# A hybrid DeltaNet layer on eight cores: two GpSimd operations are put between two substitutions

**Profiler page.** The page is one execution under the profiler, slowest core; times in us unless marked ns, Lnnn a source line. Parts: engine busy times, 40 slices in busy tenths (PEclk is TensorE's granted clock), DMA queues, the critical chain, the costliest instruction groups (busy, mean ns, idle before and its releaser), DMA issues.

```text
span 1131.2 us, 22860 instructions; the slowest of 8 cores (1111.5 to 1131.2 us)
## 1 busy us (share of the span) xinstructions
PE 978.7 (87%) x5445; PEld 639.1 (56%) x5445; DVE 590.1 (52%) x1414; ACT 586.5 (52%) x1122; POOL 576.7 (51%) x1437
## 2 busy tenths in 40 slices
PE   1385898998988889899999999889499999999997
PEld 1243676676666666677767666674144444444443
DVE  2643565757646656557657576533144444443333
ACT  4654567677666676666686776643122222222222
POOL 1206676777766777767777776713224444430000
PEclk9998899999989999989999999858799999999999
DMA  8502222223212122222231222105902222203443
GB/s 216 163 23 56 42 45 51 44 50 54 45 42 53 45 50 45 45 45 50 45 59 45 46 49 48 28 6 116 178 5 38 38 38 38 38 1 116 159 155 111
DMA packets 74718, 71.22 MB, mean 63 GB/s; under 512 B 39744, under 2 KB 56928, under 8 KB 74592
## 3 DMA queue, kind: packets, MB, share of 16 engines
q1 hardware_dynamic: 54032, 48.75, 15.3%
q0 software_dynamic: 20560, 21.01, 13.1%
HBM read 71.80 MB, written 18.94 MB: 80 GB/s over the span
## 4 chain that ended last, share of the span: by engine, by line
PE 48%; DMA 15%; DVE 12%; issue 11%; ACT 5%; SPq 4%; POOL 3%; DVEq 1%; ACTq 0%; POOLq 0%
PE p_pb L732 17%; PE p_pb L747 10%; PE p_pb L645 6%; PE p_pb L579 4%; DMA scr_x<-s_Xf 3%; PE p_pb L592 3%; DMA s_wbuf<-wsg 3%; DMA s_UVc<-scr_uv 3%; DMA scr_uv<-s_UVb 2%; SPq L386 2%; DVE s_td L1054 2%; DVE s_Xf L1010 2%; PE p_pb L605 2%; DVE s_Xf L1030 2%; DVE s_UV L1066 1%
## 5 line engine op out<-in xcount | busy, mean ns | idle before, releaser
L732 PE MATMUL p_pb<-s_hT,s_wbuf 128*128 128x512 bf16 x1024 | 225.2, 384 | 15.8 <-DMA s_wbuf<-wsg 15.8
L579 PE MATMUL p_pb<-s_hT,s_wbuf 128*128 128x512 bf16 x768 | 228.6, 395 | 0.5 <-DVE s_AQ L1033 0.5
L480 POOL TENSOR_TENSOR s_tw<-s_Xb,s_UVb 32x15 f32<-32x15 f32 (+7 forms) x480 | 141.2, 294 | 119.7 <-DMA s_Xb<-scr_x 67.1
L483 POOL TENSOR_TENSOR s_UVb<-s_UVb,s_tw 32x15 f32<-32x15 f32 (+7 forms) x480 | 144.8, 302 | 70.0 <-POOL s_tw L480 1.7
L732 PEld LDWEIGHTS p_pb<-s_hT,s_wbuf 128*128 128x128 bf16 x1024 | 101.1, 99 | 139.8 <-issue 21.7
L1066 DVE TENSOR_TENSOR s_UV<-s_UVc,s_diagm 128x512 fp32r<-128x512 f32 x64 | 68.8, 1114 | 121.6 <-DMA s_UVc<-scr_uv 120.9
L524 POOL TENSOR_TENSOR s_acc<-s_Bsb,s_acc 128x512 f32<-128x512 f32 x32 | 40.5, 1265 | 131.0 <-DVE s_xp L1130 131.0
L579 PEld LDWEIGHTS p_pb<-s_hT,s_wbuf 128*128 128x128 bf16 x768 | 63.4, 100 | 48.3 <-issue 10.0
L1119 DVE TENSOR_TENSOR s_xp<-p_pb,s_Csb 128x512 f32<-128x512 f32 x32 | 22.2, 693 | 124.5 <-PE p_pb L732 87.7
L1081 DVE TENSOR_TENSOR s_W<-s_W,p_pb 128x512 fp32r<-128x512 f32 x64 | 44.0, 687 | 53.1 <-PE p_pb L645 52.2
L605 PE MATMUL p_pb<-s_hT,s_wbuf 128*128 128x512 bf16 x256 | 70.4, 384 | 0.0
(11 more groups left out here) (160 smaller groups left out, 2278.7 us busy)
## 6 DMA issues: line engine op xcount, KB each, us to landing
s_wbuf<-wsg POOLq DMA_DIRECT2D x64, 256.0 KB, 4.7
s_xt<-x SPq DMA_DIRECT2D x16, 512.0 KB, 10.1
s_Grow<-scr_g SPq DMA_DIRECT2D x32, 256.0 KB, 3.4
scr_x<-s_Xf SPq DMA_DIRECT2D x32, 256.0 KB, 2.0
s_xr<-x SPq DMA_DIRECT2D x16, 512.0 KB, 4.3
y<-s_yt SPq DMA_DIRECT2D x16, 512.0 KB, 3.5
s_wo<-wout POOLq DMA_DIRECT2D x4, 1024.0 KB, 25.5
s_Xb<-scr_x SPq DMA_DIRECT2D x128, 8.0 KB
```

The costliest lines, as they stand in the source:

```text
L480: own.up(pool.tensor_tensor(out=tw[:, 0:i, i:16], in0=x[:, 0:i, i:i + 1].to_broadcast([32, i, 16 - i]), in1=u[:, i:i + 1, i:16].to_broadca ...
L483: own.up(pool.tensor_tensor(out=u[:, 0:i, i:16], in0=u[:, 0:i, i:16], in1=tw[:, 0:i, i:16], op=ALU.subtract))
L579: i = pe.matmul(bank(key)[:, :], lhsT=w[:, c, col[s]:col[s] + 128], rhs=hT[:, c, blk(tb)], start=(c == 0), stop=(c == 7))
L732: i = pe.matmul(bank(key)[:, :], lhsT=wbuf[n % 2][:, ch, col:col + 128], rhs=hT[:, ch, blk(tb)], start=(ch == 0), stop=(ch == 7))
```

**Old kernel.**

| what | value |
|---|---|
| median of 3 runs | 1133.83 us (1126.59 to 1135.91) |
| profiled execution | 1132.95 us, span 1131.2 us on core 3 |
| spans of the eight cores | 1111.5 to 1131.2 us |
| TensorE busy, whole span | 978.7 us (87%) |
| VectorE, ScalarE, GpSimd busy | 590.1, 586.5, 576.7 us |
| TensorE busy, 200 to 300 us | 90.88 of 100 us |
| GpSimd busy, 200 to 300 us | 71.39 of 100 us |

**Reference program.**

```python
h = rmsnorm(x, norm_in_w); proj = h @ w_in
qkv = silu(causal_depthwise_conv(qkv, conv_qkv_w))      # 8 heads of 128
A   = where(strict, (k_beta @ k.T) * decay, 0.0)         # per chunk
sol = triangular_solve(eye + A, rhs, lower=True, unit_diagonal=True)
attn_intra = where(causal, (q @ k.T) * decay, 0.0)
q_decay = q * exp(g)[..., None]
def step(S, inp):                                        # over the chunks
    v_new = u_c - w_c @ S
    o = qd @ S + a_c @ v_new
    S = S * exp(gl) + ks.T @ v_new
# then a gated short convolution, the output projection, residual and rmsnorm
```

**Patch.** GpSimd's masked copy of X (Xoff) moves from nominal 16.7 to 18.0, and its decayed queries (qc) from 25.9 to 38.2. On GpSimd's list the entries of unit n+1's mask at 38.0 and of unit n's queries at 38.2 now both stand behind unit n's release at 37.5 and ahead of unit n+1's substitution at 41.5. VectorE's spread moves from 45.0 to 46.2.

```diff
-SOLVE, BACK, SPREAD = 21.5, 37.5, 45.0
+SOLVE, BACK, DECAYED, SPREAD = 21.5, 37.5, 38.2, 46.2
@@ def parts(n):
-                yield T * n + 16.7
+                yield T * n + 18.0
                 wait_read(pool, ("G0", n))
                 wait_read(pool, ("G1", n))
@@ def decayed(n):
-                yield T * n + WINDOW + 2.5
+                yield T * n + DECAYED
                 pool.wait_ge(ec_ok, n + 1)
                 wait_read(pool, ("Cq", n))
```

**Predicted.** The prediction took the path through Xf's transfer, SyncE's issues, store, load and spread as binding, with nothing for the shorter substitution and 4 us for the spread: 1133.8 - 4 = 1130 us, between 1117 and 1138.

**Effect.** The edit saved 1.3% of the run time.

The changed kernel took 1116.88 us in the median of 4 runs (1115.45 to 1120.38), the kernel before 1131.82 us beside it. The ratio is 0.9868, 95% interval 0.9842 to 0.9895: 15 us faster. The forecast was 1130 us, and the measured median lies just under its lower bound of 1117 us. Some executions further down fell into a slower state, with the cores of one die at a lower clock; the ratios leave these out, so a ratio is not always that of the two medians.

What follows compares the result with a forecast made beforehand.

Steps and rivals of the forecast that it cites:

- the round trip that ends in the tile UV: In the recurrence, turning the 16x16 blocks of X into UV was said to idle TensorE, busy some nine tenths of it.
- The spread's shift by 1.2 nominal us: On VectorE's list: crosses no other entry (3.3 before it, 7.2 behind it, modulo 20), so the order stays.
- the store of the result waits for SyncE: SyncE issues UVb's store only behind four loads of Xb, 0.1 us after their issue; GpSimd's copy does not end last.
- ScalarE's exponential: Slower side: Ec waits for the later queries; binding every fourth unit, 8 x 1.27 us give 1144 us; given little chance.
- the collision with the spread: Queries no longer beside VectorE's spread: some 0.25 us in perhaps half of 32 units, 4 us gained.
- one chain entry of 1.70 us: VectorE's spread in the chain, read as both halves, against twice a 0.73 us median: some 0.25 us lost.
- nothing counted for the shorter substitution: GpSimd's copy ends up to 2.5 us sooner, but that falls into the wait for Xb, 4.01 and 3.72 us.
- The reason that the prediction gave: GpSimd's copy does not end last: SyncE issues the store behind Xb's loads, so 2.5 us count nothing on that path.
- its faster side: Later units or other cores whose copy ends last gain up to 2.5 us each; 1115 us if a quarter do.

**Why the prediction was wrong.**

**The cause of the gain.** The larger part came from taking the decayed queries away from VectorE's spread. With the queries moved only from beside the spread to ahead of the substitution's last step, the substitution as long as before, the kernel took 1121.51 us, 0.9930 of before: 0.7%. With the mask out as well, the same step took the ratio from 0.9976 to 0.9916: 0.6%. Moving the queries from there to behind the copy lowered the ratio by another 0.5% with either place of the mask (0.9930 to 0.9882, 0.9916 to 0.9868). The mask's own move gave 0.1 to 0.3%. These differences of ratios have no intervals of their own; the ratios' run 0.15 to 0.3% to either side. The last step of 0.5% is the least certain, since the two places of the queries were measured on different chips, each against the kernel before on the same chip. Without that reference the times fell by only 0.3 and 0.2% (1121.51 to 1118.23 us, 1119.51 to 1116.88 us), and the mean span of the eight cores hardly moved (1110.0 to 1109.5 us, 1108.2 to 1107.3 us).

**Where the collision cost time.** The prediction saw TensorE idle for the round trip that ends in the tile UV. In the recurrence the larger wait that hung on the long spread was another: the update of the state S stands right behind the spread on VectorE, and TensorE waited 12.4 us per core for it (mean of eight, 120 to 740 us), each time behind a spread of more than 1 us. With the queries away from the spread this wait was gone; the wait for the spread itself fell only from 8.9 to 5.5 us. Not all of it came back as time, since the wait for kq rose by 9.3 us.

**What was right.** The spread's shift by 1.2 nominal us crosses nothing on VectorE's list, and the instructions there are in the same order in both kernels. In most units (180 of 248) the store of the result waits for SyncE and not for GpSimd's copy. ScalarE's exponential was not held up in the steady stretch: it waited for the queries once on each core, 6.5 to 7.0 us, in the first unit. And the collision with the spread was named as a gain, in perhaps half of the units; it was in 165 of 256.

**The step that failed first: the size of the collision.** The prediction priced it at 0.25 us in half of 32 units, 4 us, from one chain entry of 1.70 us read as both halves of the spread, and from a median of 726 ns. That chain entry was only what the chain kept; the timeline there has 2.29 us for the two halves. Over the whole run the mean of the same line was 1114 ns. Against the 730 ns of the kernel after that is 384 ns for each of 64 spreads, 24.6 us in all, six times the forecast; a unit with the collision lost about 1.1 us and not 0.25. A median hides a second mode: with a maximum of 2028 ns, nearly a full 1.27 us of the queries had been added to a spread of 0.7 to 0.75 us. Some 8 us of the 24.6 reached the end (0.7% of 1130 us), twice the forecast.

**The step that failed second: nothing counted for the shorter substitution.** The prediction took three units of one core, in all of which SyncE issued the store some 0.8 us or more behind the copy, and put the shorter substitution at nothing. Against the run with the queries ahead of the last step and the mask in place, the kernel with both out is lower by 0.6% in ratio, 4.6 us in its time and 2.7 us in the mean span of the cores: some 3 to 7 us. One place is plain. In the first unit of each core the copy ends last in all kernels; from the issue of the store of X to TensorE's first use of UV that unit took 27.2 us before, 26.1 with the queries ahead of the last step, 25.5 with the queries out and 24.4 with both out (means of eight cores). The reason that the prediction gave was also too wide: over eight cores the store followed the copy directly in 68 of 248 units. 47 of them are the third unit of a head, where GpSimd also builds two sets of the next head's convolution taps, 1.4 us each, inside the substitution. With both operations out only 8 of 248 were left, the first unit of each core. The prediction did name such units as its faster side, at 1115 us if a quarter were such (a quarter of 32 at 2.5 us is 20 us, so 1114), and 68 of 248 is 27%. But this count does not explain the gain. With the queries ahead of the last step, moving the mask took it from 105 to 33 and gave 0.1%; moving the queries out then took it from 33 to 8 and gave 0.5%. What the shorter substitution is worth beyond the first unit, and by which wait, stays open.

**The rival that misled for a while.** With the queries inside the substitution, three steps from its end, the spread was as short as after the change (732 ns) and the kernel still took 1130.37 us, as before. There the queries met the product pk of 128x4 elements, which rose from 213 to 461 ns on the slowest core, and which stands ahead of the transfer of Xf to DRAM. Moving them on to a place hardly beside either gave 0.6% back (0.9992 to 0.9930). At the place three steps from the end the wait for S was gone too, but TensorE waited 10.4 us for kq (4.4 before) and 4.1 us for the tile AQ, which is computed behind Xf (0.1 before). The loss is a collision again, with an operation of five hundred elements.

**What to carry to other kernels.**

Compare mean, median and maximum of each group before pricing a move: a mean far above the median is a sign of a collision, and a maximum near the sum of two durations says with what to compare the timeline. Ask then what stands behind the long instruction on its engine's list: here the costlier wait was for the instruction behind it. When work is moved on GpSimd, list what VectorE does at the new place, small operations ahead of a transfer above all, since one of 128x4 elements was held up as long here as one of 128x512 (0.16 us rose to 1.25 us). Count a wait that changes hands over all units and cores, the periodic odd ones included, and not over a window of three; and look at what takes a wait's place before calling its fall a gain.

**What the runs showed of the hardware.**

In these traces VectorE and GpSimd held each other up by as much as a whole instruction, and only in certain forms. The spread, with both inputs in SBUF (the large on-chip memory; PSUM is the small one that TensorE writes), took 0.68 to 0.86 us away from the queries and up to 2.03 us beside them; pk took 0.16 us alone and up to 1.25 us. A tensor-by-scalar operation on 128x4 elements in SBUF was stretched too: it took 0.15 us alone and up to 1.21 us with the queries three steps from the end (mean of eight cores 334 ns against 194 before). VectorE's operations with an input in PSUM were not: the scaling of V, which ran beside the queries in 74 of 256 units before, shows
```profile
L1041 DVE TENSOR_TENSOR s_Vs<-p_pb,s_sk x32: 676/678/691, 86.6 to 731.2; 128x512 fp32r<-128x512 f32 x32
```
and in the run with the queries three steps from the end, Xf's product from PSUM kept 339 to 353 ns. The reciprocal of 128x4 elements in SBUF kept its time too: 177 to 180 ns in every kernel, and 0.18 us beside the queries in the meeting shown above. The Trainium skill, page "SBUF — State Buffer", section "SBUF: two separate sides", says that VectorE and GpSimd share one pair of SBUF ports, held for the whole instruction by whichever starts first; its section "Who interferes with whom" exempts VectorE operations with at most one SBUF input outside the two-port modes. The traces agree: a maximum of 2.03 us is a spread of 0.75 us that waited for nearly all of a 1.27 us operation, and the products from PSUM were left alone.
